# Filler products in three waits of TensorE, and a layer's last down-projection chunk loaded as two transfers

## The chip, the cores and the metric

The kernel runs on one core of a Trainium2 chip. The metric is the device time of one execution in microseconds (us). Engines are named as in the profile: PE (TensorE, with PEld for its weight loads), DVE (VectorE), ACT (ScalarE), POOL (GpSimd) and SP (SyncE, which here only issues transfers).

## What is computed

A decoder trunk of two layers on 256 tokens of width 1024, all in float32. Cut to what matters:

```python
for l in range(DEPTH):                                   # DEPTH = 2
    h = rms_norm(x, attn_norm_g[l])
    proj = h @ w_in[l]
    o_a, o_b, o_c = gla(proj), moba_attention(proj), hgrn(proj)
    x = x + concatenate([o_a, o_b, o_c]) @ w_out[l]
    h2 = rms_norm(x, ffn_norm_g[l])
    x = x + hierarchical_moe(h2, ...)                    # 4 groups x 4 experts, top 1 group, top 2 experts in it
# moe: y = sum over 16 experts of comb[:, e] * ((silu(t @ w_g[e]) * (t @ w_u[e])) @ w_d[e])
#      w_g, w_u: 1024 x 512, w_d: 512 x 1024
```

## The kernel before

Each engine runs its own program, written out by hand in the order of execution, and waits on semaphores for the others. A layer has these stages.

**Norm and transpose.** ACT sums the squares of each of the two token tiles of 128 (L1003) and takes the root (L1005), DVE normalises (L1279), PE transposes 16 blocks (L559, `transpose_tokens`), DVE and ACT copy the result out with the gain (L1284, L1024). PE then waits for `h_t_ready` and for the first chunk of the projection weights, and starts the projections (L567, L575).

**Attention parts and output projection**, whose products alternate with waits for DVE and ACT; then `turn_x` (L717) and `router_logits` (L726).

**Router.** DVE picks the experts in a chain of some twenty small operations (L1498 to L1513). PE waits for `experts_chosen`, counts slots (L871, L872), waits for DVE's selection matrix (L1474), and gathers the first pair's tokens with 16 products (`gather`, L878), with two small products (L898, L899) between the two halves.

**Experts.** The 16 experts run as eight pairs; each expert has 64 slots for its tokens, so a product has 64 output rows and the two experts of a pair stand side by side in the array. A pair has six weight chunks of 2 MB: gate 0, gate 1, up 0, up 1 (L926, 32 products), down 0 and down 1 (L953, 16 products, in banks 5 and 6). The ring has six slots, and four further buffers in the attention stage's memory serve every second pair. SP issues a chunk's load as soon as the chunk that held the buffer is used (`expert_chunks_used`); loads run in one queue, in order. The last two issued in a layer are down 0 and down 1 of the last pair, at the end of the layer's part of the sync block. After a pair ACT scales its result out of banks 5 and 6 in two halves of 512 columns (L1212), and POOL scatters the rows to `y_rows` in memory.

**End of a layer.** For all but the last pair the rows come back from `y_rows` by two loads that POOL issues (L1652, one for each token tile), and DVE adds them to `x_tok` with four operations (L1591, L1592). The last pair does not go through memory: PE multiplies its result with the transposed selection (L968, four products of 512 columns, called z0 to z3 here), and DVE adds each (L1599). z2 waits for the first of these additions and z3 for the second, as the banks are reused. DVE runs in order, so L1599 stands behind all four of L1591 and L1592. Then the next layer's norm begins; SP loads its weights once both `y_rows` loads have landed.

A float32 product shows up in the trace as two records, so the 16 products of one projection unit are "x32".

Of the kernel before, what the change touches and what calls it, by code (L numbers as in the profile page):

```python
# [35 lines left out]
P = 128  # L36
D_MODEL = 1024
# [158 lines left out]
def build(nc, a, out):  # L196
    with ExitStack() as ctx:
# [198 lines left out]
        m_htc = signal("hidden_t_copied", 1)  # L396
        m_yc = signal("down_copied", 2)
        s_z = signal("last_pair_scattered", 4)
        s_xadd = signal("last_pair_added", 4)
# [41 lines left out]
        def _(sp):  # L441
# [4 lines left out]
            for l in range(DEPTH):  # L446
# [84 lines left out]
                base = half * 2  # L531
                for j in range(EXTRA, RING):
                    sp.wait_ge(m_free.sem, m_free.at(base, j + 1 - 2 * RING))
                    load_expert(PAIRS - 1, 1, j)
            for t in range(NT):
# [6 lines left out]
        def _(pe):  # L542
# [186 lines left out]

            lin_c, moba_c = (0, 1, 6, 7), (2, 3, 4, 5)  # L730
            pe.wait_ge(s_ident, 16)
            base, half = 0, 0
            for l in range(DEPTH):
                transpose_tokens(l)
                pe.wait_ge(s_ht.sem, s_ht.at(l, 4))

# [130 lines left out]
                router_logits(l, OUT_CHUNKS - 2)  # L867
                s_lg.by(router_logits(l, OUT_CHUNKS - 1))
                pe.wait_ge(s_sel1.sem, s_sel1.at(l, 1))
                chosen = rt[:, 0:NT * EXPERTS].rearrange("p (t e) -> p t e", t=NT)  # L870
# [33 lines left out]
                def expert_pair(q, k, last_pair=False, turn_next=False):  # L904
# [40 lines left out]
                    for j in (4, 5):  # L945
                        expert_chunk_in(j)
                        w = expert_chunk(k, j, D_MODEL)
                        for c in range(2):
                            for nh in range(2):
                                for e in range(2):  # L950
                                    r0 = e * SLOTS
                                    row = EXPERT_CHUNKS[j][1] * 2 + c
                                    last = mm(banks[r0:r0 + SLOTS, 5 + nh, :], hid_t[:, row, r0:r0 + SLOTS],  # L953
                                              w[:, e, c, nh * 512:(nh + 1) * 512], start=row == 0, stop=row == FC - 1,
                                              tile_position=(0, r0), skip_group_check=True)
                        m_free.by(last)
                    if not last_pair:
# [15 lines left out]
                expert_pair(inner, 0, turn_next=True)  # L973
                expert_pair(inner, 1, last_pair=True)
                half = half + inner + 1
                base = half * 2
# [3 lines left out]
        def _(act):  # L980
# [36 lines left out]
            for l in range(DEPTH):  # L1017
# [183 lines left out]

                def expert_pair(it, k):
                    act.wait_ge(m_free.sem, m_free.at(it, 2))
                    m_silu.by(fn(silu_g, banks[:, 3, :].rearrange("s (p c) -> s c p", c=FC), ACT.Silu))  # L1204
                    act.wait_ge(m_ht.sem, m_ht.at(it, 1))
                    m_htc.by(fn(hid_t, banks[:, 3, :].rearrange("p (c s) -> p c s", c=FC), ACT.Copy))  # L1206
                    act.wait_ge(m_free.sem, m_free.at(it, RING))
                    act.wait_ge(m_idx.sem, m_idx.at(it, 1))

                    act.wait_ge(m_yfree.sem, m_yfree.at(it, 0))  # L1210
                    for nh in range(2):
                        m_yc.by(fn(y_e[:, nh * 512:(nh + 1) * 512], banks[:, 5 + nh, :], ACT.Copy, scale=slot_w[:, k:k + 1]))  # L1212

# [5 lines left out]
                s_swc.by(fn(sel_t, banks[:, 7, 0:SEQ], ACT.Copy))  # L1219
                expert_pair(base + 2 * inner + 1, 1)  # L1220
                base = base + 2 * inner + 2
# [460 lines left out]
```

## Time and profile before

| | us |
|---|---|
| median of 3 runs | 795.73 |
| lowest and highest | 790.86, 799.64 |
| the profiled execution, its own time | 796.27 |
| its span, first to last instruction | 794.5 |
| PE busy | 747.5 |
| DVE busy | 220.3 |
| ACT busy | 200.3 |
| mean granted PE clock, share of full speed | 0.983 |

The profile is of one execution. Start times count from the start of the span. The granted clock is 1.00 where PE runs at 2.4 GHz and 0.50 where it runs at 1.2 GHz; a stretch with a value between has some of both. The trace has no clock record from before 17 us and prints 1.00 there.

### The profile page before, as it was taken

What the parts mean: (1) busy time and instruction counts of PE and PEld (TensorE: products, weight loads), DVE (VectorE), ACT (ScalarE), POOL (GpSimd) and SP (SyncE); (2) the same over time, 40 slices, a digit from 0 to 9 for tenths busy, and PEclk for the clock granted to TensorE, in tenths of its full rate; (3) what the DMA queues carried; (4) which work ended last, traced back from release to release, by engine and by line L of the source; (5) the groups of instructions that cost most, each with busy time, mean ns of one, the idle gap of its engine ahead of it and who ended that gap; (6) DMA issues with size and microseconds to landing.
All of it is one profiled execution on the core that took longest, in us unless ns stands there. A gap on an engine that the chain in (4) does not pass through costs nothing.

```text
span 794.5 us, 12289 instructions
## 1 busy us (share of the span) xinstructions
PE 747.5 (94%) x5284; PEld 423.1 (53%) x5284; DVE 220.3 (28%) x529; ACT 200.3 (25%) x388; POOL 21.4 (3%) x30
## 2 busy tenths in 40 slices
PE   5999998979999999999789999999799999999996
PEld 4855865864444434443268567668643444344431
DVE  3157736032110101010330766541420110011003
ACT  4144347240110110011131542662310100110010
POOL 0001000000000000001000010000000000000010
PEclk9999999989999999999989999999899999999999
DMA  9846242965999999999894372348579999999994
GB/s 376 359 175 231 93 176 99 388 271 217 420 420 420 422 422 415 419 419 420 347 431 190 132 257 93 123 167 362 212 300 421 418 422 421 420 417 421 420 418 188
DMA packets 34011, 253.07 MB, mean 319 GB/s; under 512 B 3253, under 2 KB 3381, under 8 KB 7088
## 3 DMA queue, kind: packets, MB, share of 16 engines
q1 hardware_dynamic: 29280, 239.21, 73.4%
q0 software_dynamic: 4256, 12.04, 4.1%
q10 hardware_dynamic: 432, 1.19, 0.4%
q8 instruction: 33, 0.54, 0.3%
q14 instruction: 10, 0.08, 0.0%
HBM read 247.74 MB, written 12.58 MB: 328 GB/s over the span
## 4 chain that ended last, share of the span: by engine, by line
PE 77%; DMA 13%; DVE 5%; ACT 4%; issue 1%; SPq 0%; ACTq 0%; DVEq 0%
PE banks L926 21%; PE banks L953 13%; DMA ring<-in_w_exp_down_dram 12%; PE banks L575 11%; PE banks L567 9%; PE banks L878 7%; PE banks L705 7%; PE banks L625 2%; DMA ring<-in_mixer_weights_dram 1%; PE banks L968 1%; ACT att_buf L1145 1%; PE banks L726 1%; PE banks L936 1%; PE banks L685 1%; PE banks L647 1%
## 5 line engine op out<-in xcount | busy, mean ns | idle before, releaser
L953 PE MATMUL banks<-ring,work 128*64 128x512 f32 x512 | 117.7, 611 | 8.2 <-DMA ring<-in_w_exp_down_dram 7.3
L575 PE MATMUL banks<-ring,work 128*128 128x512 f32 (+2 forms) x320 | 114.2, 513 | 0.0
L926 PE MATMUL banks<-ring,work 128*64 128x512 f32 x512 | 111.6, 594 | 0.9 <-issue 0.9
L575 PEld LDWEIGHTS banks<-ring,work 128*128 128x128 f32 x320 | 60.1, 190 | 46.4 <-issue 42.0
L926 PE MATMUL banks<-att_buf,work 128*64 128x512 f32 x384 | 84.2, 595 | 0.0
L567 PE MATMUL banks<-work,ring 128*128 128x256 f32 x320 | 75.3, 395 | 2.9 <-DMA ring<-in_mixer_weights_dram 1.6
L953 PEld LDWEIGHTS banks<-ring,work 128*64 128x64 f32 x512 | 35.9, 140 | 77.5 <-issue 65.0
L878 PEld LDWEIGHTS banks<-work,n_buf 128*128 128x128 f32 x512 | 63.6, 200 | 25.0 <-issue 22.7
L878 PE MATMUL banks<-work,n_buf 128*128 128x128 f32 x512 | 71.8, 292 | 2.1 <-DVE work L1474 2.1
L926 PEld LDWEIGHTS banks<-ring,work 128*64 128x64 f32 x512 | 36.3, 137 | 70.3 <-issue 69.6
L567 PEld LDWEIGHTS banks<-work,ring 128*128 128x128 f32 x320 | 62.9, 199 | 12.5 <-ACT work L1024 1.9
L1580 DVE TENSOR_TENSOR work<-work,banks 128x512 f32<-128x512 f32 x16 | 11.0, 688 | 199.0 <-PE banks L926 199.0
L1535 DVE TENSOR_TENSOR work<-banks,par_all 128x512 f32<-128x512 f32 x32 | 22.1, 692 | 148.0 <-PE banks L878 148.0
L705 PE MATMUL banks<-ring,n_buf 128*128 128x256 f32 x256 | 57.5, 382 | 0.0
L1212 ACT ACTIVATE work<-banks,small 128x512 f32<-128x512 f32 x32 | 20.2, 683 | 136.5 <-PE banks L953 136.5
L926 PEld LDWEIGHTS banks<-att_buf,work 128*64 128x64 f32 x384 | 26.9, 137 | 51.2 <-issue 50.2
L705 PEld LDWEIGHTS banks<-ring,n_buf 128*128 128x128 f32 x256 | 48.0, 190 | 6.7 <-issue 0.7
L1206 ACT ACTIVATE work<-banks 128x512 f32<-128x512 f32 x16 | 9.6, 597 | 136.9 <-PE banks L936 136.9
L1204 ACT ACTIVATE work<-banks 128x512 f32<-128x512 f32 x16 | 9.6, 597 | 101.2 <-PE banks L926 101.2
L1633 POOL DMA_INDIRECT y_rows<-work,slot_row x14 | 13.8, 988 | 579.2 <-ACT work L1212 579.2
L926 PE MATMUL banks<-work 128*64 128x512 f32 x128 | 28.8, 593 | 0.0
L1326 DVE TENSOR_TENSOR work<-att_buf,work 128x768 f32<-128x768 f32 x16 | 15.3, 957 | 31.5 <-ACT work L1064 31.5
(215 smaller groups left out, 586.2 us busy)
## 6 DMA issues: line engine op xcount, KB each, us to landing
ring<-in_w_exp_down_dram SPq DMA_DIRECT2D x32, 2048.0 KB, 16.3
ring<-in_mixer_weights_dram SPq DMA_DIRECT2D x16, 2048.0 KB, 13.8
ring<-in_w_exp_up_dram SPq DMA_DIRECT2D x16, 2048.0 KB, 17.4
att_buf<-in_w_exp_gate_dram SPq DMA_DIRECT2D x16, 2048.0 KB, 18.0
ring<-in_w_exp_gate_dram SPq DMA_DIRECT2D x16, 2048.0 KB, 14.7
att_buf<-in_w_exp_up_dram SPq DMA_DIRECT2D x8, 2048.0 KB, 19.0
work<-in_w_exp_up_dram SPq DMA_DIRECT2D x8, 2048.0 KB, 22.1
y_rows<-in_consts_dram POOLq DMA_DIRECT2D x8, 512.0 KB, 6.4
```

Source lines behind the costliest of these rows:

```text
L567: last = mm(banks[:, unit_bank[u], i * SEQ:(i + 1) * SEQ], w[:, c, f0 + i * P:f0 + (i + 1) * P], h_t[:, c, :], start=c == 0, stop=c == KC - 1)
L575: last = mm(banks[:, bank, i * n:(i + 1) * n], h_t[:, c, t * P:(t + 1) * P], w[:, c, f0:f0 + n], start=c == 0, stop=c == KC - 1)
L625: last = mm(banks[kb:kb + width, 4 + i, col:col + width], k_[r0:r1, f, t * P + kb:t * P + kb + width], q_[r0:r1, f, t * P + qb:t * P + qb ...
L705: last = mm(banks[:, wo_bank[j], t * OUT_COLS:(t + 1) * OUT_COLS], mix_t[:, c, t * P:(t + 1) * P], w[:, c, :], start=c == lin_c[0], stop=c ...
L878: last = mm(banks[:, hf, c * P:(c + 1) * P], xn[:, t, 4 * hf + c, :], sel[:, k, t, :], start=t == 0, stop=t == NT - 1)
L926: last = mm(banks[r0:r0 + SLOTS, bank, :], xg[:, row, r0:r0 + SLOTS], w[:, e, c, :], start=j % 2 == 0 and c == 0, stop=j % 2 == 1 and c == ...
L953: last = mm(banks[r0:r0 + SLOTS, 5 + nh, :], hid_t[:, row, r0:r0 + SLOTS], w[:, e, c, nh * 512:(nh + 1) * 512], start=row == 0, stop=row = ...
L1212: m_yc.by(fn(y_e[:, nh * 512:(nh + 1) * 512], banks[:, 5 + nh, :], ACT.Copy, scale=slot_w[:, k:k + 1]))
L1326: v.tensor_tensor(q_lvl[n % 2], qf, f, ALU.mult)
L1535: m_xg.by(v.tensor_tensor(xg[:, 4 * half:4 * half + 4, :], banks[:, half, :].rearrange("p (c s) -> p c s", c=4), bc(g, 4, P), ALU.mult))
L1580: m_h.by(v.tensor_tensor(hid, silu_g, banks[:, 4, :].rearrange("s (p c) -> s c p", c=FC), ALU.mult))
L1633: pool.indirect_dma_start(out=y_rows[:, :], out_offset=bass.IndirectOffsetOnAxis(ap=slot_row[:, k:k + 1], axis=0), in_=y_e, in_offset=None ...
```

## The change

`keep_busy` issues products into a bank that nobody reads: their operands are memory that is already filled (the zeroed `small`, or the constants), and they wait for no one but, at the start, for the zeroing of `small`. They stand in four places of PE's program: seven of 256 columns ahead of everything; two of 256 after each layer's transposes; three of 512 and one of 256 after the router's logits; three of 256 after z3 of the first layer. Apart from these, the last pair's down 1 chunk of a layer comes by two transfers of 1 MB in place of one of 2 MB, the first with the rows that the first four of its eight products use, the second with the others. PE waits for the second at the fifth product. ACT's first copy out of the last pair waits for the sixth product of the chunk (`last_pair_half_down`), the second for the eighth as before.

```diff
+            def keep_busy(bank, n, src, times=1):
+                for _ in range(times):
+                    mm(banks[:, bank, 0:n], src[:, 0:P], src[:, 0:n], start=True, stop=True)
+
+            steady = view(cst, CONSTS["chunk_keep"][0], 2 * SEQ)
+            pe.wait_ge(m_free.sem, m_free.ahead)
+            keep_busy(7, SEQ, small[:, 256:512], 7)
             pe.wait_ge(s_ident, 16)
...
                 transpose_tokens(l)
+                keep_busy(6, SEQ, small[:, 256:512] if l == 0 else steady, 2)
                 pe.wait_ge(s_ht.sem, s_ht.at(l, 4))
...
                 s_lg.by(router_logits(l, OUT_CHUNKS - 1))
+                keep_busy(7, 2 * SEQ, steady, 3)
+                keep_busy(7, SEQ, steady)
                 pe.wait_ge(s_sel1.sem, s_sel1.at(l, 1))
...
                         for c in range(2):
+                            if last_pair and j == 5 and c == 1:
+                                pe.wait_ge(s_row3, 16 * (l + 1))
                             for nh in range(2):
...
+                                if last_pair and j == 5 and c == 1 and nh == 0:
+                                    s_ldn.by(last)
...
                 expert_pair(inner, 1, last_pair=True)
+                if l < DEPTH - 1:
+                    keep_busy(6, SEQ, steady, 3)
...
-                for j in range(EXTRA, RING):
-                    sp.wait_ge(m_free.sem, m_free.at(base, j + 1 - 2 * RING))
-                    load_expert(PAIRS - 1, 1, j)
+                w_last = a["w_exp_down"][l, EXPERTS - 2:EXPERTS].rearrange("e (p c) n -> p e c n", p=P)
+                sp.wait_ge(m_free.sem, m_free.at(base, EXTRA + 1 - 2 * RING))
+                load_expert(PAIRS - 1, 1, EXTRA)
+                sp.wait_ge(m_free.sem, m_free.at(base, RING - 2 * RING))
+                for c, done in ((0, s_slot[RING - 1]), (1, s_row3)):
+                    sp.dma_start(expert_chunk(1, RING - 1, D_MODEL)[:, :, c], w_last[:, :, FC - 2 + c]).then_inc(done, 16)
...
-                    act.wait_ge(m_free.sem, m_free.at(it, RING))
+                    if last_pair:
+                        act.wait_ge(s_ldn.sem, s_ldn.at(l, 1))
+                    else:
+                        act.wait_ge(m_free.sem, m_free.at(it, RING))
...
                     for nh in range(2):
+                        if last_pair and nh == 1:
+                            act.wait_ge(m_free.sem, m_free.at(it, RING))
```

The code of the changed kernel is some lines longer, so L559 becomes L564, L567 becomes L572, L953 becomes L972 and L968 becomes L989; L740 is the filler. On PE, from the last pair's down chunks of the first layer to the second layer's first projection, there stood:

```order
L953 MATMUL banks<-ring,work 64x512 [waits slot4_in]
L953 MATMUL banks<-ring,work 64x512 x7
L953 MATMUL banks<-ring,work 64x512 [waits slot5_in]
L953 MATMUL banks<-ring,work 64x512 x7
L968 MATMUL banks<-work 128x512 [waits down_copied,last_selection_t_copied]
L968 MATMUL banks<-work 128x512 [waits down_copied]
L968 MATMUL banks<-work 128x512 [waits last_pair_added,down_copied] x2
L559 MATMUL banks<-cst,n_buf 128x128 [waits tokens_normed]
L559 MATMUL banks<-cst,n_buf 128x128 x7
```

and now stands, up to the wait ahead of the projection:

```order
L972 MATMUL banks<-ring,work 64x512 [waits slot5_in]
L972 MATMUL banks<-ring,work 64x512 x3
L972 MATMUL banks<-ring,work 64x512 [waits last_down_rows_in]
L972 MATMUL banks<-ring,work 64x512 x3
L989 MATMUL banks<-work 128x512 [waits down_copied,last_selection_t_copied]
L989 MATMUL banks<-work 128x512 [waits down_copied]
L989 MATMUL banks<-work 128x512 [waits last_pair_added,down_copied] x2
L740 MATMUL banks<-cst 128x256 x3
L564 MATMUL banks<-cst,n_buf 128x128 [waits tokens_normed]
L564 MATMUL banks<-cst,n_buf 128x128 x7
L564 MATMUL banks<-cst,n_buf 128x128 [waits tokens_normed]
L564 MATMUL banks<-cst,n_buf 128x128 x7
```

The chunk's eight products are cut into four and four, and three fillers stand between z3 and the transposes. Two more fillers stand behind these transposes. In the router PE's program had, from the last logits to the slot counts:

```order
L726 MATMUL banks<-par_all,work 128x20 [waits x_t_copied]
L726 MATMUL banks<-par_all,work 128x20 x3
L871 MATMUL banks<-work,cst 128x32 [waits experts_chosen]
L872 MATMUL banks<-work,cst 128x16
L878 MATMUL banks<-work,n_buf 128x128 [waits expert_tokens_normed,selection]
```

and has now:

```order
L731 MATMUL banks<-par_all,work 128x20 [waits x_t_copied]
L731 MATMUL banks<-par_all,work 128x20 x3
L740 MATMUL banks<-cst 128x512 x3
L740 MATMUL banks<-cst 128x256
L888 MATMUL banks<-work,cst 128x32 [waits experts_chosen]
L889 MATMUL banks<-work,cst 128x16
L895 MATMUL banks<-work,n_buf 128x128 [waits expert_tokens_normed,selection]
```

The four fillers stand between the logits and the wait for `experts_chosen`; none stands between the slot counts and the gather.

## Rows read from the trace of the kernel before

**Rows 1.** The page: the chain's shares of the span by engine.
```profile
PE 77%; DMA 13%; DVE 5%; ACT 4%; issue 1%; SPq 0%; ACTq 0%; DVEq 0%
```
**Rows 2.** Waits of PE: us in total, times, longest us.
```profile
PE banks L559 <- DVE n_buf L1279: 10.8, 3, 8.2
PE banks L871 <- DVE work L1513: 8.5, 2, 4.3
PE banks L953 <- DMA ring<-in_w_exp_down_dram: 7.3, 4, 3.0
```
**Rows 3.** The chain in order of time: start us, us, what.
```profile
1.66 11.60 DMA ring<-in_mixer_weights_dram
13.40 8.96 PE banks L567 x32
...
29.69 6.91 PE banks L567 x32
...
177.87 3.49 PE banks L878 x16
...
249.58 1.98 PE banks L878 x16
...
675.47 3.65 PE banks L953 x16
...
780.40 5.37 PE banks L953 x16
...
786.71 1.96 PE banks L968 x4
```
**Rows 4.** Busy time by stretch, then granted clock (PEclk), DMA share, GB/s.
```profile
118.00:120.00 2.00, 1.47 (x20) 1.15 (x15) 1.93 (x7) 1.72 (x8) 0.00 (x0) 1.00 1.03 426
120.00:122.00 2.00, 0.80 (x6) 0.64 (x6) 1.29 (x6) 1.96 (x9) 0.00 (x0) 1.00 0.43 180
176.00:178.00 2.00, 0.96 (x5) 0.86 (x5) 1.15 (x7) 0.60 (x3) 0.00 (x0) 0.50 1.04 442
184.00:187.60 3.60, 3.47 (x16) 1.25 (x18) 2.71 (x22) 1.12 (x1) 0.00 (x0) 1.00 0.02 5
250.00:300.00 50.00, 49.04 (x262) 21.53 (x263) 5.50 (x18) 6.20 (x9) 1.94 (x2) 1.00 1.01 421
399.00:402.40 3.40, 1.09 (x8) 0.86 (x8) 3.05 (x6) 1.93 (x5) 0.00 (x0) 1.00 1.07 456
402.40:404.20 1.80, 1.67 (x8) 1.27 (x8) 1.46 (x3) 0.73 (x4) 0.00 (x0) 0.60 0.95 410
781.50:785.00 3.50, 3.50 (x10) 0.97 (x8) 3.43 (x4) 0.00 (x0) 0.00 (x0) 0.52 0.06 26
```
**Rows 5.** Timeline, the start: start us, us, engine line op, [idle before <-releaser].
```profile
1.20 0.46 DVE L1239 MEMSET small<- 128x480 f32 x1
```
**Rows 6.** Timeline, the router of the first layer.
```profile
169.63 1.92 PE L726 MATMUL banks<-par_all,work 128*128 128x20 f32 x16
175.80 0.64 PE L871 MATMUL banks<-work,cst 128*128 128x32 f32 x2 [4.25 <-DVE work L1513]
176.25 0.59 PE L872 MATMUL banks<-work,cst 128*128 128x16 f32 x2
```
**Rows 7.** Timeline, last pair's end and layer boundary, first layer.
```profile
391.99 1.23 DVE L1592 TENSOR_TENSOR x_buf<-x_buf,ring 128x1024 f32<-128x1024 f32 x1
...
395.95 1.48 DVE L1599 TENSOR_TENSOR x_buf<-x_buf,banks 128x512 f32<-128x512 f32 x2 [2.74 <-PE banks L968]
...
400.79 1.09 PE L559 MATMUL banks<-cst,n_buf 128*128 128x128 f32 x8 [2.04 <-DVE n_buf L1279]
...
405.40 9.23 PE L567 MATMUL banks<-work,ring 128*128 128x256 f32 x32 [1.31 <-ACT work L1024]
```
**Rows 8.** Timeline, last pair's end, second layer.
```profile
784.23 1.23 DVE L1592 TENSOR_TENSOR x_buf<-x_buf,ring 128x1024 f32<-128x1024 f32 x1
...
787.91 1.48 DVE L1599 TENSOR_TENSOR x_buf<-x_buf,banks 128x512 f32<-128x512 f32 x2 [2.46 <-PE banks L968]
```

More of the change, by code:

```diff
@@ L397, in build @@
         m_yc = signal("down_copied", 2)
+        s_row3 = sem("last_down_rows_in")
+        s_ldn = signal("last_pair_half_down", 1)
         s_z = signal("last_pair_scattered", 4)
@@ L1200, in _, with expert_pair @@
                 inner = act.value_load(inner_i[0:1, l:l + 1], min_val=PAIRS // 2 - 1, max_val=PAIRS // 2 * ROUNDS - 1)
-                def expert_pair(it, k):
+                def expert_pair(it, k, last_pair=False):
                     act.wait_ge(m_free.sem, m_free.at(it, 2))
@@ L1219, in _ @@
                 s_swc.by(fn(sel_t, banks[:, 7, 0:SEQ], ACT.Copy))
-                expert_pair(base + 2 * inner + 1, 1)
+                expert_pair(base + 2 * inner + 1, 1, last_pair=True)
                 base = base + 2 * inner + 2
```

## The prediction

> **What bounds the kernel now.** The page's busy times and its chain come first: PE is busy for 747.5 of 794.5 us (the table above) and carries 77% of the chain, transfers 13% [rows 1]. So only two things can bring much: PE's own products in less time, or its waits. The waits of PE are few [rows 2]: 10.8 us for the normalised tokens in three waits (8.2 of it at the start), 8.5 in the two routers, 7.3 for down-projection weights in four waits, of which 3.0 is the longest. The next view is the chain in order of time, with the timeline beside it, read for groups with the same work and unlike times [rows 3, 7]. A projection unit of 16 products takes 6.91 us at 29.69 but 8.96 as the first of the kernel and 9.23 as the first of layer 2. A half gather takes 1.98 us in the expert stage but 3.49 in the router. The 8 products of a down chunk take 3.65 us, but 5.37 in the last chunk of a layer. The granted clock tells why [rows 4]: it is 0.50 at 176 to 178 us, 0.60 at 402.4 to 404.2, 0.52 at 781.5 to 785, always after PE stood for some us, and 1.00 in the dense stretches between. Each such stretch costs one half of its slow part.
>
> The expert stage has a second bound. At 250 to 300 us the DMA engines are busy throughout at 421 GB/s, and PE at 98% [rows 4]. At 184 to 187.6 us they are idle: every buffer is full, and the stream begins again when PE has used its first chunk. From there to the last chunk the stream sets when that chunk lands. A gain before the first chunk moves the stream along and is kept; a gain within the stage would only lengthen the wait for the last chunk.
>
> **The change, part by part.**
>
> *Fillers at the start.* A unit of 16 products of 256 columns in 6.91 us makes 0.43 us a product, 0.86 at the low clock. The seven begin when `small` is zeroed (1.20 + 0.46 = 1.66 us) [rows 5] and take at most 6.0 us, to 7.7, ahead of the first transposes, which wait for their tokens until 8.2 us [rows 2]. Their cover is that wait. If the clock then is at its high level, the transposes end earlier, but the first weights land only at 1.66 + 11.60 = 13.26 [rows 3], so this brings nothing by itself; the two further fillers lie in that wait. What is gained is the first unit: 8.96 - 6.91 = 2.05 us.
>
> *Router.* Four fillers, 3 x 0.86 + 0.43 = 3.0 us at the high clock, in a wait of 4.25 us [rows 6]: hidden, with 1.25 to spare. At the low clock they would take 6.0 and delay L871 by 1.7; but PE comes from dense work at clock 1.00 there. If the high clock holds, the first half gather falls from 3.49 to 1.98 us (1.5), and the slot counts, 1.04 us from 175.80 to the end of L872 [rows 6], to about 0.5: the products of 20 columns at high clock take 1.92 us for 16 records, 0.12 each, and there are four records. Together 2.0 us a layer, 4.0 for two, and the first expert chunk, so the stream, moves along.
>
> *Boundary.* Three fillers (1.3 us) lie in the 2.04 us before the first transposes [rows 7]. If the clock holds, the second eight transposes take 1.09, like the first eight, in place of 1.67 us (0.6) [rows 4, 7] and the first unit 6.91 in place of 9.23 (2.3). Together 2.9. Two fillers (0.9) lie in the 1.31 us ahead of that unit. The next layer's first weights must be there by then: SP issues them once the `y_rows` loads have landed, before 391.99 - 1.23 = 390.8, where the last L1591 starts [rows 7]; the first 2 MB at 421 GB/s take 5 us, to about 397, and PE wants them at 400 at the earliest. Not a bound.
>
> *The last chunk in two transfers.* Now PE stands about 3.0 us, then works 5.37 us from 780.40. With halves, the four products on the first (1.8 us at high clock) are done in that wait, since 1 MB at the stream's rate is 2.5 us. Only four follow the second landing: 1.8 us, and ACT may begin after two of them, 0.9 us after 780.4. From the end of the products to z0 ACT's copy and the hand-overs take 786.71 - 785.77 = 0.94 us [rows 3], so z0 would start at 780.40 + 0.91 + 0.94 = 782.3 rather than 786.7: 4.4 us. But not all of it comes through: DVE has L1592 until 784.23 + 1.23 = 785.46, and L1599, now at 787.91, stands behind it [rows 8]. So 787.91 - 785.5 = 2.4 us. In the first layer L1592 ends at 393.22 and L1599 starts at 395.95 [rows 7]: 2.7 us. Together 5.1; what is late next is the return of the `y_rows`, which sets L1591 and L1592. Since z0 (0.98 us) is done at 783.3, 2.2 us before DVE is free, the second half may land that much later than the whole does now at no cost. The two added issues on SP stand last in its queue of the layer and nobody waits behind them until the next layer's loads. A half has runs of 4 KB where the whole chunk has 8 KB, and shares the engines with the `y_rows` loads; no row shows a weight transfer with such runs. Bounds: no cost, or each half at half of the stream's rate, 5 us more for the chunk. I take nothing, as the stream's rate stayed at 421 GB/s over all kinds of chunk, and as 2.2 us are covered.
>
> The Trainium skill speaks against this part ("Perfetto Trace Analysis", DMA Optimizations): it advises larger transfers where bandwidth is the limit, and smaller ones for an earlier start if the DMA engines are generally idle, which they are not here. By it the halves would bring nothing and the sum would be 9.0 instead of 14.1. I weigh the trace higher, since the gain comes from work done on the first half, not from rate.
>
> *Sum.* 2.05 + 4.0 + 2.9 + 5.1 = 14.1 us if the clock holds at every place. It need not. The clock stayed at 1.00 at 118 to 122 us with 1.7 us of idleness in one piece or near it, and fell after 2.04 + 0.54 us of idleness with 1.09 of work between (399 to 402.8) [rows 4]. What idleness is left now? Start: 1.6 us pieces. Router: 1.25, then 1.0 behind the slot counts, 2.3 in 3 us. Wait of z2 for DVE: z1 done near 784.2, z2 from 785.5 + 0.8 = 786.3, 2.1 us in each layer. So the start and the boundary should hold, and the two routers and the two z waits are about even. One fall costs about what it cost in the last chunk, 5.37 - 3.65 = 1.7; at z2 and z3 (1.97 us of work) about 1.0, as it comes late. With one router and one z wait falling: 14.1 - 2.7 = 11.4. From the profiled execution's 796.27: 784.9, rounded to 785. Its own time is 0.5 above the median of the runs, so the forecast for a median is the same within that.
>
> The skill puts the warm-up cost of the clock at less than one per cent of a typical kernel's span ("TensorE: Matmul & The Clock Gate", Part 1). Here the six slow stretches come to 2.05 + 4.0 + 2.9 + 3.4 = 12.4 us, 1.6% of the span; the measurement decides.
>
> **The rivals.**
>
> *A: the fillers do not hold the clock* (because what is left of the waits is enough to drop it everywhere, or zeros and ones as operands don't count as work). Then only the halves remain: 796.3 - 5.1 = 791.2. For it: 2.3 us of idleness remain in the router. Against: from the start on, seven plus two fillers fill most of the wait.
>
> *B: the halves bring nothing*, since the last half lands later by what its shorter runs and the `y_rows` loads cost (from 4.4 us on nothing is left), while the fillers work: 796.3 - 9.0 + 1.7 for one router = 789.0. For it: the engines are saturated to the end. Against: 2.2 us of cover.
>
> *C: slower.* The clock is at its low level already while the fillers run, and they outlast their waits. In the routers 6.0 - 4.25 = 1.7 each; at the boundary 2.6 - 2.04 = 0.5 and 1.7 - 1.3 = 0.4; z2 and z3, that start cold after their wait, 2.0 a layer, which eats 4.0 of the halves' 5.1. Sum: 3.4 + 0.9 + 4.0 - 5.1 = 3.2 slower, 799.5. It decides from the point where the clock is low before the router's fillers start. Against: the clock is 1.00 up to there, and PE dense.
>
> *D: more than the forecast.* All places hold, and the shorter runs let the `y_rows` loads through earlier, so DVE is free sooner: 14.1 plus up to 2 us, 780 to 782.
>
> **How the numbers follow.** The forecast (785, own range 781.5 to 787.5) 0.58; D 0.14; A 0.12; B 0.12; C 0.04. The range takes in B and most of D, and nearly A: 780.5 to 790.5. The three runs of before lie 9 us apart, so a median may be off by some us too. A change of about 1% (8 us) is what can be told from none. Faster by over that, below 787.8: the forecast nearly whole, and D, 0.70. Within: A, B and the forecast's edge, 0.27. Slower: 0.03, a part of C.
>
> **What would show each step.** Right: L572's first unit near 6.9 us in both layers; L895's first eight near 2.0; granted clock 1.00 in the router and at the boundary; L972's last eight in two groups of four with the second on the landing; the last pair's first addition (now L1599) starting as the last L1592 ends. Wrong: L564 starting behind a filler; a clock of 0.50 behind the fillers; the last half landing over 2 us later than the chunk does now, measured from the first expert chunk.

## The result and the profile after

| | before | changed |
|---|---|---|
| median of 12 runs, us | 795.73 | 787.35 |
| lowest and highest | 790.86, 799.64 | 784.97, 789.63 |
| ratio to before, 95% interval | | 0.9899 (0.9878 to 0.9920) |
| the profiled execution's own time | 796.27 | 787.37 |
| its span | 794.5 | 785.6 |
| mean granted clock | 0.983 | 0.996 |

The changed kernel is 8.4 us faster, about 1.0%. The time lies in the predicted range of 780.5 to 790.5 and 2.35 us above the forecast of 785. Of all executions reported here one, of the kernel with the boundary's fillers alone, took 1656.71 us, twice as long as the others, and is left out of its ratio. The page has, to set beside [rows 1], the busy time of PE (which rose, as the fillers count as work) and the chain's shares:

```profile
PE 753.3 (96%) x5328; PEld 423.6 (54%) x5328; DVE 220.3 (28%) x529; ACT 200.6 (26%) x388; POOL 21.4 (3%) x30
PE 77%; DMA 14%; DVE 4%; ACT 3%; issue 1%; SPq 0%; DVEq 0%
```

PE's waits (us in total, times, longest us) answer to [rows 2]:

```profile
PE banks L972 <- DMA ring<-in_w_exp_down_dram: 8.5, 6, 3.0
...
PE banks L888 <- DVE work L1541: 2.3, 2, 1.2
...
PE banks L564 <- DVE n_buf L1307: 2.1, 4, 0.7
```

The waits of the transposes fell from 10.8 to 2.1 us and those of the router from 8.5 to 2.3: the fillers lie in them. The wait for down weights did not fall. It rose, from 7.3 in four to 8.5 in six.

The chain in order of time (start us, us, what) answers to [rows 3]:

```profile
13.47 7.15 PE banks L572 x32
...
175.69 2.05 PE banks L895 x16
...
180.47 13.95 PE banks L943 x64
...
387.38 1.94 PE banks L972 x8
...
399.49 7.17 PE banks L572 x32
...
566.55 13.95 PE banks L943 x64
...
773.04 3.68 PE banks L972 x8
776.72 5.09 PE banks L989 x8
```

The first unit of each layer takes 7.15 and 7.17 us, where it took 8.96 and 9.23, and the router's first half gather 2.05 where it took 3.49. In the first layer the last four products of the chunk take 1.94 us. In the second they take 3.68, and z0 to z3 5.09. The granted clock says why. This is busy time by stretch, then clock, DMA share and GB/s, as in [rows 4]:

```profile
169.60:174.00 4.40, 3.28 (x10) 1.43 (x9) 3.67 (x23) 4.38 (x3) 0.00 (x0) 1.00 1.02 432
174.00:178.00 4.00, 2.93 (x25) 2.84 (x25) 1.79 (x11) 0.87 (x3) 0.00 (x0) 1.00 0.95 403
378.30:382.60 4.30, 3.65 (x16) 1.09 (x16) 0.53 (x3) 0.00 (x0) 0.00 (x0) 1.00 1.03 411
773.00:776.60 3.60, 3.56 (x8) 0.77 (x8) 2.32 (x2) 0.69 (x1) 0.00 (x0) 0.50 0.00 0
776.60:779.00 2.40, 2.40 (x5) 1.18 (x4) 0.17 (x1) 0.69 (x1) 0.00 (x0) 0.50 0.00 0
```

Of these stretches the clock is 1.00 through the router and at the first layer's end, and 0.50 at the second layer's end. The timeline of the first layer's end (start us, us, engine line op, idle before and its releaser) answers to [rows 7]:

```profile
382.24 1.23 DVE L1619 TENSOR_TENSOR x_buf<-x_buf,ring 128x1024 f32<-128x1024 f32 x1 [3.77 <-DMA ring<-y_rows]
382.63 1.94 PE L972 MATMUL banks<-ring,work 128*64 128x512 f32 x8 [0.67 <-DMA ring<-in_w_exp_down_dram]
...
387.04 1.22 DVE L1619 TENSOR_TENSOR x_buf<-x_buf,ring 128x1024 f32<-128x1024 f32 x1 [2.32 <-DMA ring<-y_rows]
...
387.38 1.94 PE L972 MATMUL banks<-ring,work 128*64 128x512 f32 x8 [2.80 <-DMA ring<-in_w_exp_down_dram]
...
390.62 1.48 DVE L1627 TENSOR_TENSOR x_buf<-x_buf,banks 128x512 f32<-128x512 f32 x2 [1.09 <-PE banks L989]
...
393.44 0.69 DVE L1627 TENSOR_TENSOR x_buf<-x_buf,banks 128x512 f32<-128x512 f32 x1 [0.17 <-PE banks L989]
```

Count from the layer's first expert product, which was at 184.13 and is at 180.47. For the kernel before, the chain and the timeline have:

```profile
184.13 13.95 PE banks L926 x64
...
387.99 1.23 DVE L1591 TENSOR_TENSOR x_buf<-x_buf,ring 128x1024 f32<-128x1024 f32 x1 [5.95 <-DMA ring<-y_rows]
388.44 5.35 PE L953 MATMUL banks<-ring,work 128*64 128x512 f32 x16 [2.90 <-DMA ring<-in_w_exp_down_dram]
...
390.73 1.23 DVE L1591 TENSOR_TENSOR x_buf<-x_buf,ring 128x1024 f32<-128x1024 f32 x1 [0.25 <-DMA ring<-y_rows]
```

The chunk landed at 204.3 before. Now its first half is used from 202.2 and its last half from 206.9: 2.6 us later than the whole was. The first tile's `y_rows` came 2.1 us earlier (201.8 in place of 203.9), the second's at the same time (206.6). In the second layer, from 566.55, the last half is used at 206.5 in place of 203.9.

All the bytes together took as long as before. From 198.0 to 204.0 the engines moved 407 GB/s (378.47 to 384.47; before, 382.13 to 388.13, it was 408), from 204.0 to 206.0 only 156 (before 160), and then almost nothing. Only the order of the landings changed: before, the chunk landed first and the second tile's rows last; now the chunk's last half lands last of all.

Between the same points of both traces the gain adds up as follows: 1.8 us to the router (175.80, now 174.03), 1.9 in it, 1.7 at the first layer's end (395.95 - 184.13 = 211.8 for the first addition to z, now 210.1), 2.6 at the boundary, 1.9 in the second router, and then 1.0 lost at the second layer's end. That is 8.9, the difference of the spans.

### The profile page after: what moved, and what is told of

Same layout as the page of the kernel before. It is cut to its first block, busy times and chain, and to the rows that moved or that the text cites. A ratio compares the mean times of both kernels' runs of the same rounds, so it can differ in the third digit from the quotient of the medians.

```text
span 785.6 us, 12379 instructions
## 1 busy us (share of the span) xinstructions
PE 753.3 (96%) x5328; PEld 423.6 (54%) x5328; DVE 220.3 (28%) x529; ACT 200.6 (26%) x388; POOL 21.4 (3%) x30
## 3 DMA queue, kind: packets, MB, share of 16 engines
q0 software_dynamic: 4256, 12.04, 4.1%
## 4 chain that ended last, share of the span: by engine, by line
PE 77%; DMA 14%; DVE 4%; ACT 3%; issue 1%; SPq 0%; DVEq 0%
PE banks L943 21%; DMA ring<-in_w_exp_down_dram 12%; PE banks L972 12%; PE banks L580 12%; PE banks L572 9%; PE banks L710 7%; PE banks L895 7%; PE banks L630 2%; DMA ring<-in_mixer_weights_dram 1%; PE banks L989 1%; ACT att_buf L1168 1%; PE banks L731 1%; PE banks L953 1%; PE banks L690 1%; PE banks L652 1%
## 5 line engine op out<-in xcount | busy, mean ns | idle before, releaser
L972 PE MATMUL banks<-ring,work 128*64 128x512 f32 x512 | 116.5, 604 | 9.4 <-DMA ring<-in_w_exp_down_dram 8.5
L972 PEld LDWEIGHTS banks<-ring,work 128*64 128x64 f32 x512 | 35.1, 138 | 77.7 <-issue 62.2
L895 PEld LDWEIGHTS banks<-work,n_buf 128*128 128x128 f32 x512 | 60.7, 192 | 25.0 <-issue 22.7
L572 PE MATMUL banks<-work,ring 128*128 128x256 f32 x320 | 71.4, 380 | 2.1 <-DMA ring<-in_mixer_weights_dram 1.7
L895 PE MATMUL banks<-work,n_buf 128*128 128x128 f32 x512 | 68.9, 283 | 2.1 <-DVE work L1502 2.1
L572 PEld LDWEIGHTS banks<-work,ring 128*128 128x128 f32 x320 | 60.0, 190 | 10.8 <-issue 2.9
```

Of the source, the lines that this page charges most:

```text
L572: last = mm(banks[:, unit_bank[u], i * SEQ:(i + 1) * SEQ], w[:, c, f0 + i * P:f0 + (i + 1) * P], h_t[:, c, :], start=c == 0, stop=c == KC - 1)
L895: last = mm(banks[:, hf, c * P:(c + 1) * P], xn[:, t, 4 * hf + c, :], sel[:, k, t, :], start=t == 0, stop=t == NT - 1)
```

## The experiments

Two theories stood at first. **S**: the fillers carry the gain, and what PE gains on the first half is given back, since the last half lands later. **The prediction's own account**: the landing is unchanged and the halves are worth 5.1 us. Each ratio below is to executions of the kernel before taken along with that kernel; their medians lie between 795.39 and 796.68 us. Where us are given beside a ratio, they are that share of 795.7.

**The halves alone.** All `keep_busy` calls are left out.

```diff
-            keep_busy(7, SEQ, small[:, 256:512], 7)
...
-                keep_busy(6, SEQ, small[:, 256:512] if l == 0 else steady, 2)
...
-                keep_busy(7, 2 * SEQ, steady, 3)
-                keep_busy(7, SEQ, steady)
...
-                if l < DEPTH - 1:
-                    keep_busy(6, SEQ, steady, 3)
```

> The kernel before with the last down chunk in two transfers and none of the fillers. In the trace of the changed kernel the last half landed 206.9 us after the layer's first expert product (L943 at 180.47, landing at 387.34), the whole chunk of before 204.3 after it (184.13, 388.40). Theory S (what is gained on the first half is mostly given back by that later landing): about 1.7 us in the first layer, as in the changed kernel (first addition 210.2 us after the first expert product, in place of 211.8), and between that and nothing in the second: 792.5 to 794.5. The prediction's own term (landing unchanged): 5.1 us, 790.6. If the clock falls in the last chunk, z0 to z3 run cold in one or both layers, and it is 794 to 796.

Measured: 794.6 us, ratio to before 0.9997 (0.9971 to 1.0023). The halves alone bring nothing that can be told from none. In the chain of that trace the clock also fell behind the last wait of the first layer (z0 to z3 in 5.00 us), and the boundary was cold:

```profile
389.12 2.49 PE banks L968 x8
391.61 5.00 PE banks L985 x8
...
403.25 9.22 PE banks L572 x32
```

**The fillers alone.** The last chunk comes whole.

```diff
-                for c, done in ((0, s_slot[RING - 1]), (1, s_row3)):
-                    sp.dma_start(expert_chunk(1, RING - 1, D_MODEL)[:, :, c], w_last[:, :, FC - 2 + c]).then_inc(done, 16)
+                load_expert(PAIRS - 1, 1, RING - 1)
...
-                            if last_pair and j == 5 and c == 1:
-                                pe.wait_ge(s_row3, 16 * (l + 1))
...
-                    if last_pair:
-                        act.wait_ge(s_ldn.sem, s_ldn.at(l, 1))
-                    else:
-                        act.wait_ge(m_free.sem, m_free.at(it, RING))
+                    act.wait_ge(m_free.sem, m_free.at(it, RING))
```

> The changed kernel with the last down chunk in one transfer again (and ACT's first copy after the whole chunk), all fillers in place. Theory S: the fillers carry nearly the whole gain: 1.75 at the start, 1.9 in each router, 2.6 at the boundary, 8.1 us, so 787.6, as fast as the changed kernel within 1.5 us. The prediction's terms: 9.0 less one router that falls, 788.4, and the changed kernel 4 us faster than this one. The chunk lands about 204.2 us after the first expert product, and its products take 5.4 us.

Measured: 788.8 us, 0.9918 (0.9888 to 0.9947), 6.5 us faster than before, and 1.5 us behind the changed kernel, within both intervals. This is as S has it: by the medians the fillers carry about four fifths of the gain. The prediction's own account, by which the changed kernel would be 4 us faster than this one, does not fit.

**Why does the last half land later?** Theory **R**: its runs are of 4 KB where the chunk had 8 KB, and beside the `y_rows` loads of POOL's queue it gets a smaller share of the engines. **K**: 4 KB runs are slow in themselves. **T**: having two transfers costs. The windows above speak against K: at 378.3 to 382.6 the engines moved 411 GB/s with both kinds under way, and all the bytes were through no later than before (156 GB/s at 204.0 to 206.0, before 160). The next kernel keeps two transfers but cuts by expert, so with runs of 8 KB; PE waits for both.

```diff
-                for c, done in ((0, s_slot[RING - 1]), (1, s_row3)):
-                    sp.dma_start(expert_chunk(1, RING - 1, D_MODEL)[:, :, c], w_last[:, :, FC - 2 + c]).then_inc(done, 16)
+                for e, done in ((0, s_slot[RING - 1]), (1, s_row3)):
+                    sp.dma_start(expert_chunk(1, RING - 1, 2 * D_MODEL)[:, e, 0],
+                                 w_last[:, e, FC - 2:FC].rearrange("p c n -> p (c n)")).then_inc(done, 16)
...
-                            if last_pair and j == 5 and c == 1:
+                            if last_pair and j == 5 and c == 0:
```

> The changed kernel, but the last chunk's two transfers are cut by expert instead of by rows, so that their runs are of 8 KB like those of every other weight load; PE waits for both before its first product of the chunk. Theory R (the later landing comes from 4 KB runs, which take turns with the 4 KB runs of the y_rows loads and so get a smaller share of the engines): the second transfer lands 204.3 us after the first expert product, the first y_rows tile is there at about 203.9, as in the kernel before. Theory T (the cost is of having two transfers): it lands at 206.6 or later. Time: near the kernel with fillers alone.

Measured: 787.8 us, 0.9922 (0.9887 to 0.9956). The first expert product is at 181.54, and the timeline has:

```profile
385.15 1.23 DVE L1620 TENSOR_TENSOR x_buf<-x_buf,ring 128x1024 f32<-128x1024 f32 x1 [6.02 <-DMA ring<-y_rows]
385.82 5.35 PE L973 MATMUL banks<-ring,work 128*64 128x512 f32 x16 [3.19 <-DMA ring<-in_w_exp_down_dram]
```

385.82 - 181.54 = 204.3, as before the change, and the first `y_rows` tile at 203.6. So T is out: in this trace two transfers land no later than one, as long as their runs stay at 8 KB.

**Shorter runs for the `y_rows`.**

```diff
-                    pool.dma_start(y_back[:, t], src).then_inc(s_yin[t], 16)
+                    for h in range(2):
+                        cols = slice(h * 512, (h + 1) * 512)
+                        pool.dma_start(y_back[:, t, :, cols], src[:, :, cols]).then_inc(s_yin[t], 16)
```

> The changed kernel with each y_rows load cut into two of 512 columns, so with runs of 2 KB beside the weights' 4 KB. Theory R: the weights get the share that they had before, and the last half lands near 204.3 us after the first expert product in place of 206.9; z0 and z1 then are done before DVE has added the y_rows, whose last tile still lands at 206.6, and each layer's end gains about 1.1 us: 785 to 786. Theory K (4 KB runs are slower in themselves): the last half lands at 206.6 to 206.9 as in the changed kernel, and the time does not move from 787.4.

Measured: 786.9 us, 0.9895 (0.9861 to 0.9928), as the changed kernel; the last half is used at 207.7 (389.25, first expert product 181.58). Read alone this speaks for K and against R. But the edit did not do what it was for. POOL's queue on the page of the changed kernel and of this one (packets, MB, share):

```profile
q0 software_dynamic: 4256, 12.04, 4.1%
```

```profile
q0 software_dynamic: 4320, 12.04, 4.2%
```

Halving the runs of 4.2 MB of `y_rows` loads would have added some 1000 packets, and only 64 were added: the packets stayed about as large. The run decides nothing between R and K.

**The `y_rows` loads behind the weights.** SP issues them, last in its own queue of the layer.

```diff
+                sp.wait_ge(s_yst, l + 1)
+                for t in range(NT):
+                    src = y_rows[:, :].rearrange("(k t p) d -> p t k d", k=2, t=NT)[:, t]
+                    sp.dma_start(y_back[:, t], src).then_inc(s_yin[t], 16)
...
                 passed(m_free.sem, m_free.at(it, Y_SLOT + 1))
-                for t in range(NT):
-                    src = y_rows[:, :].rearrange("(k t p) d -> p t k d", k=2, t=NT)[:, t]
-                    pool.dma_start(y_back[:, t], src).then_inc(s_yin[t], 16)
+                pool.sem_inc(s_yst, 1)
```

> The changed kernel, but the two y_rows loads are issued by SP, behind the last weight chunk in the same queue, in place of by POOL in a queue of their own. They then can't take a share while the weights still come. Theory R (the halves' later landing is a share lost to the y_rows loads): the last half lands about 5 us earlier than in the changed kernel (2.1 MB at 418 GB/s), near 202 us after the first expert product in place of 206.9; the last y_rows tile still lands near 206.5, and DVE's additions to z0 start near 209.1 in place of 210.2: 1 us a layer, and PE has no wait for the last half in which the clock can fall, so 784.5 to 786. Theory K (4 KB runs are slow in themselves): the last half lands at 204.5 or later. Theory T (two transfers cost by their number): not before 204.

Measured: 786.8 us, 0.9890 (0.9859 to 0.9920). Both down chunks run without a break, the first expert product being at 181.67:

```profile
379.21 7.09 PE L977 MATMUL banks<-ring,work 128*64 128x512 f32 x32 [0.42 <-ACT work L1234]
385.56 1.47 ACT L1245 ACTIVATE work<-banks,small 128x512 f32<-128x512 f32 x2 [6.48 <-PE banks L977]
...
391.60 3.75 PE L994 MATMUL banks<-work 128*128 128x512 f32 x4 [3.25 <-DVE x_buf L1632]
```

Twelve products of 0.43 us come before the last four in that row, so these start near 384.4, and the last half, still with runs of 4 KB, had landed by 202.7. That rules out K's 204.5 or later, and T's 204, and leaves R. The time hardly moved, and missed the 784.5 to 786 expected: PE, done sooner, now waits 3.25 us for DVE ahead of z2, the clock falls there, and z2 and z3 take 3.75 us in place of 1.97.

**The same with the chunk whole.**

```diff
-                for c, done in ((0, s_slot[RING - 1]), (1, s_row3)):
-                    sp.dma_start(expert_chunk(1, RING - 1, D_MODEL)[:, :, c], w_last[:, :, FC - 2 + c]).then_inc(done, 16)
+                load_expert(PAIRS - 1, 1, RING - 1)
```

> As e5_y_behind, with the last down chunk again in one transfer and ACT's first copy after the whole chunk. Theory R: once the y_rows loads stand behind the weights, the last chunk lands before PE comes to it (203 us after the first expert product), whole or in halves, and nothing of the two-transfer part is left to gain: 786.0 to 787.5, as e5_y_behind (786.8) within the interval; PE has no wait at the last chunk's products. If the halves are worth something of their own, it is 1.5 us or more slower than e5_y_behind.

Measured: 784.2 us, 0.9871 (0.9834 to 0.9908). First expert product at 180.72:

```profile
382.40 3.65 PE L974 MATMUL banks<-ring,work 128*64 128x512 f32 x16 [0.22 <-DMA ring<-in_w_exp_down_dram]
...
390.80 1.96 PE L991 MATMUL banks<-work 128*128 128x512 f32 x4 [1.83 <-DVE x_buf L1626]
```

The whole chunk lands at 201.7, 2.6 us ahead of where it did before the change. PE waits 0.22 us for it, not the 2.9 of before. Once the order of the loads is right there is nothing left for the halves. This kernel was even faster than the 786.0 to 787.5 expected, and than the one with halves, by 2.6 us of the medians or 1.5 by the ratios, with intervals that overlap. What the two traces show for it: the later z0 and z1 leave PE only 1.83 us of waiting ahead of z2, and the clock held.

**DVE in another order.** z0 and z1 are added between the two tiles' `y_rows`, and z2 and z3 have banks of their own.

```diff
-                        bank = (7, 2)[i % 2]
+                        bank = (7, 2, 0, 1)[i]
-                        if i >= 2:
-                            pe.wait_ge(s_xadd.sem, s_xadd.at(l, i - 1))
...
-                    s_yadd.by(last)
-                    dve.wait_ge(s_yadd.sem, s_yadd.at(l, 1))
-                    for i in range(4):
-                        t, nh = i // 2, i % 2
+                        if t == 0:
+                            link(last)
+                        else:
+                            s_yadd.by(last)
+                            dve.wait_ge(s_yadd.sem, s_yadd.at(l, 1))
+                        for i in (2 * t, 2 * t + 1):
+                            nh = i % 2
```

> As e5_y_behind, with DVE adding z0 and z1 behind the first tile's y_rows, ahead of the second tile's, and with z2 and z3 in banks of their own, so that PE waits for no addition. Theory R and the prediction's account of DVE as the last bound: what ends the layer is DVE's work behind the first y_rows tile, which lands near 204: 4 x 1.23 + 4 x 0.7 = 7.7 us, so the fourth addition to z ends near 212 us after the first expert product in place of 213.7; 1.5 us a layer better than the changed kernel, and no fall of the clock at the end: 782.5 to 784.5. If DVE is not the bound there, no faster than e5_y_behind.

Measured: 783.5 us, 0.9859 (0.9828 to 0.9890). The timeline of the first layer's end:

```profile
384.68 1.23 DVE L1622 TENSOR_TENSOR x_buf<-x_buf,ring 128x1024 f32<-128x1024 f32 x1 [6.50 <-DMA ring<-y_rows]
...
390.92 1.29 DVE L1633 TENSOR_TENSOR x_buf<-x_buf,banks 128x512 f32<-128x512 f32 x2
...
393.52 3.38 PE L569 MATMUL banks<-cst,n_buf 128*128 128x128 f32 x16 [3.34 <-DVE n_buf L1310]
```

The fourth addition ends 211.8 us after the first expert product (390.92 + 1.29 - 180.38), in the changed kernel 213.7 (393.44 + 0.69 - 180.47), and the timeline shows DVE at work without a gap from the landing of the first `y_rows` tile (384.68) to there. So in this kernel DVE is the last bound of the layer. The prediction had it as the bound of the changed kernel, where it still waited 1.09 us for z0. The transposes now ran at the low clock (3.38 us for 16), behind a wait of 3.34.

**More fillers.**

```diff
-                    keep_busy(6, SEQ, steady, 3)
+                    keep_busy(6, 2 * SEQ, steady, 5)
...
                 s_pos.by(mm(banks[:, 5, 16:32], all_ones, chosen[:, 0], start=False, stop=True, skip_group_check=True))
+                keep_busy(7, SEQ, steady, 2)
```

> As e6_y_behind_reordered, with five fillers of 512 columns in place of three of 256 behind z3 (PE stood 3.3 us there in that trace and its 16 transposes then ran cold, 3.38 us), and two of 256 behind the router's slot counts, in the second wait of 1.04 us. Theory P: transposes in 1.09 + 1.09 us, 0.7 us gained on the path, and the router's first gather 2.05 us in both layers in every execution: 782 to 783.5. If the falls that are left are of other origin, as e6: 783.5.

Measured: 782.1 us, 0.9837 (0.9801 to 0.9873), the lowest median of the study, 13.0 us below before by the ratio; its interval overlaps that of the kernel without the further fillers, so what these bring is read from the trace alone. The wait ahead of the transposes is filled and they run at the high level:

```profile
388.92 4.46 PE L745 MATMUL banks<-cst 128*128 128x512 f32 x10
...
393.58 1.09 PE L569 MATMUL banks<-cst,n_buf 128*128 128x128 f32 x8 [0.21 <-DVE n_buf L1311]
```

**One place at a time**, all with the chunk whole. First the start:

```diff
-                keep_busy(6, SEQ, small[:, 256:512] if l == 0 else steady, 2)
+                if l == 0:
+                    keep_busy(6, SEQ, small[:, 256:512], 2)
...
-                keep_busy(7, 2 * SEQ, steady, 3)
-                keep_busy(7, SEQ, steady)
...
-                if l < DEPTH - 1:
-                    keep_busy(6, SEQ, steady, 3)
```

> The kernel before with only the fillers of the start (seven, and two after the first layer's transposes). Theory P (each filler pays when it holds the clock in that execution, and where the clock falls depends on how its changes lie to the program, which differs from execution to execution): between 0 and 2 us, 1 in the mean, 794.5. The prediction's fixed 2.05: 793.3. In the trace the first projection unit takes 7.1 or 8.9 us. The kernel without any filler (halves only) had 7.14 there once, so part of this gain is there without the fillers.

Then the router:

```diff
-            keep_busy(7, SEQ, small[:, 256:512], 7)
...
-                keep_busy(6, SEQ, small[:, 256:512] if l == 0 else steady, 2)
...
-                if l < DEPTH - 1:
-                    keep_busy(6, SEQ, steady, 3)
```

> The kernel before with only the router's fillers. Prediction: 2.0 us a layer, 4.0, less a fall: 791 to 793. Theory P: the wait of 4.25 us always drops the clock without fillers, and with them it falls in some executions only (one of eight routers with fillers so far was cold), so 3.3 to 4.5 us: 791.5. The first half gather takes 2.05 us where it holds, 3.4 where not.

And the boundary:

```diff
-            keep_busy(7, SEQ, small[:, 256:512], 7)
...
-                keep_busy(6, SEQ, small[:, 256:512] if l == 0 else steady, 2)
+                if l > 0:
+                    keep_busy(6, SEQ, steady, 2)
...
-                keep_busy(7, 2 * SEQ, steady, 3)
-                keep_busy(7, SEQ, steady)
```

> The kernel before with only the fillers of the layer boundary (three behind z3 of the first layer, two behind the second layer's transposes). The prediction's term: 0.6 for the transposes and 2.3 for the first unit, 2.9 us: 793. Theory P: this place held in all seven kernels with fillers there that were traced but one, where the transposes were cold and the unit not, so about 2.6: 793. With the start alone at 0.9987 and the router alone at 0.9952 of before, a ratio of 0.9965 here would add up to the 0.9918 of all fillers.

| fillers | ratio (interval) | us of 795.7 | the prediction's term |
|---|---|---|---|
| start | 0.9987 (0.9965 to 1.0009) | 1.0 | 2.05 |
| router, both layers | 0.9952 (0.9929 to 0.9976) | 3.8 | 4.0 |
| boundary | 0.9980 (0.9957 to 1.0004) | 1.6 | 2.9 |
| all | 0.9918 (0.9888 to 0.9947) | 6.5 | 9.0 |

The three places add up to 6.4 us, and all of them together give 6.5. Only the router's is clear of none by itself. The boundary alone was expected at a ratio of 0.9965 and came to 0.9980, within its interval.

The traces of all thirteen kernels, before and changed among them, one execution each, show how often a place holds:

| place | cold without fillers | cold with fillers |
|---|---|---|
| first unit of the kernel (7.15 or 8.9 us) | 3 of 4 | 1 of 9 |
| router's first half gather (2.05 or 3.2 to 3.8), two each | 8 of 8 | 2 of 18 |
| first unit of layer 2 (7.17 or 8.8 to 9.3) | 4 of 4 | 0 of 9 |

The kernel with the halves alone has no filler, and its first unit was warm all the same:

```profile
13.00 7.14 PE banks L572 x32
```

The kernel with all fillers and the whole chunk had them, and its first unit was cold:

```profile
13.21 8.83 PE banks L571 x32
```

Nothing differs up to there between this one and the changed kernel. So what the start is worth differs from execution to execution.

## Why the prediction held, and where it did not

The forecast was 785 us, with an own range of 781.5 to 787.5; measured 787.35, faster by 1.0%. Sign and size are right. The sum that led there is not: its largest term, the halves, failed, and the falls that it allowed for came in another place. The time is nearer to rival B's 789.0 than to the forecast, and B's account (the fillers work, the halves bring nothing) is the one that the runs bear out; the range took in both.

- **Start.** 2.05 forecast, 1.8 in the profiled pair, 1.0 (interval -0.7 to 2.8) by itself. The fillers lie in the waits as worked out, and the first transposes started when their tokens came. The term took one execution's cold unit as the rule, and one of four kernels without fillers was warm there.
- **Router.** 2.0 a layer forecast, 1.9 and 1.9 in the profiled pair, 3.8 for two by itself. Right, and with it that the whole expert stage moves along with its first chunk. The chance of a fall there was set too high: even chances were assumed, and 2 of 18 were cold.
- **Boundary.** 2.9 forecast, 2.6 in the profiled pair (0.6 for the transposes, 2.1 for the unit), 1.6 by itself with an interval that holds 2.9.
- **The halves.** 5.1 forecast, about nothing measured by themselves (0.9997), and 1.5, within the intervals, on top of the fillers. This is the step that failed: "I take nothing, as the stream's rate stayed at 421 GB/s over all kinds of chunk, and as 2.2 us are covered." The rate of all loads together did hold, until they ran out near 204. The weights' share of it did not: with 4 KB runs beside the `y_rows` loads the last half landed 2.6 us later. The bound of 5 us more was on paper, but it was set aside by a total rate, which says nothing of how two queues share it. The cover was too large as well. From the landing to the first addition the trace has 3.24 us (387.38 to 390.62), where the sum had 2.83 (0.91 + 0.94 + 0.98), and L1592 ended 4.8 us after the landing in the first layer, not 5.1 as in the second; so 1.5 us were covered there, not 2.2. The other 1.1 was lost, and 1.7 us of 2.7 was left. In the second layer the clock fell in the wait for the last half (2.98 us, against 2.96 before the change), and unlike before it stayed low through z0 to z3, 5.09 us in place of 3.93. The end of layer 2 was 1.0 us slower than before.
- **The allowance.** 2.7 was taken off for one router and one z wait. In the profiled pair no router fell, and the falls came at the second layer's last products (1.7) and z (1.2).
- **Rival D** was right that the shorter runs let the `y_rows` through: the first tile came 2.1 us earlier. But DVE ends with the second tile, which came when it always had, and nothing was won.
- **Rival C** did not occur: no filler outlasted its wait in the profiled execution. **Rival A** is out by the table above.

Of the prediction's signs, two came out against it: the last half landed over 2 us later than the chunk did, and the first addition to z started 1.1 us after the last L1592's end and not with it.

The rule of the Trainium skill on splitting ("Perfetto Trace Analysis", DMA Optimizations: smaller transfers may help where the engines are generally idle) was the better guide here. The engines were busy up to 204 (share 1.03 at 378.3 to 382.6), and the split brought nothing by itself (0.9997). The figure of the other page ("TensorE: Matmul & The Clock Gate", Part 1: the warm-up costs less than one per cent of a typical span) can be set beside the fillers alone, which took 0.8% off the time (0.9918); the slow stretches that the prediction counts in the trace of before were 1.6% of its span, which is above that figure.

So the total came out near by luck, because two errors met. In the profiled pair the halves brought 0.7 us in place of 5.1, their falls of the clock included, while the 2.7 us taken off for falls elsewhere was not needed; the fillers' three places brought 8.2 in place of 9.0. That makes 8.9 of the 11.4 forecast.

## What to carry to other kernels

Before a transfer is split, ask what shares the engines with it: here the shorter runs lost share to another queue though the total rate stayed. If the other queue's data is needed later, put it behind the first in the same queue; here that brought the landing of the whole chunk forward by 2.6 us (204.3 to 201.7), and the split was then worth nothing. A filler is worth what the slow stretch behind its wait costs, and that has to be counted over several executions, since the same place is warm in one and cold in another. And whoever makes PE ready earlier ahead of a wait lengthens that wait, so that the clock may fall in it: 1.83 us ahead of z2 left it high, 3.25 us did not.

## What the runs showed of the hardware

- A load with 4 KB runs, with POOL's loads beside it, landed 2.6 us later than the same bytes with 8 KB runs, at a total rate of 407 GB/s against 408 in the 6 us up to 204.0. Cut in two with 8 KB runs it was not late at all (204.3). That the engines serve the two queues in turns by the packet fits all of this but was not measured by itself.
- Cutting POOL's loads from 4 KB to 2 KB runs left their packets: 4320 in place of 4256 for the same 12.04 MB.
- Products that nobody reads, over the constants, kept the granted clock at 1.00 through most of the routers' waits: with them 2 of 18 first gathers were cold, without them 8 of 8. At the start, where their operands are zeros, 1 of 9 first units was cold with them and 3 of 4 without.
